# Hybrid encoder step on one core: x is loaded ahead of the first adaLN weights, the first adaLN products keep the weights stationary, and ten adaLN blocks move from the projection into attention

## The chip, the core and the metric

The kernel runs on one core of a Trainium2 chip. The metric is the device time of one execution in microseconds (us). A core has a TensorE (PE; its weight loads are listed apart as PEld), a VectorE (DVE), a ScalarE (ACT), a GpSimd (POOL) and a SyncE (SP), each with its own instruction stream, and 16 DMA engines. In this kernel SyncE and ScalarE issue all DMAs. Each of the two has its own queue: SyncE's is called q1 and ScalarE's q10 in the profile.

## What is computed

Two layers of a transformer-like trunk over 1024 prompt frames and 32 sample frames (T = 1056 columns), model width 1024. Cut to what matters here:

```python
def _trunk_layer(x, c, ...):
    mod = jax.nn.silu(c) @ w_ada + b_ada              # adaLN: c is (1, 1024), w_ada (1024, 6144)
    sh1, sc1, g1, sh2, sc2, g2 = jnp.split(mod[:, None, :], 6, axis=-1)
    h = _rmsnorm(x, norm1_g) * (1.0 + sc1) + sh1      # needs the first 2048 columns of mod
    mix, new_state = _token_mixers(h, ...)            # retention, forgetting and differential attention
    x = x + g1 * (mix @ w_out)
    h = _rmsnorm(x, norm2_g) * (1.0 + sc2) + sh2
    x = x + g2 * (jnp.square(jax.nn.relu(h @ w_up)) @ w_down)
    return x, new_state
```

There are two vectors c, one for the prompt and one for the sample frames, so mod has two columns. All is float32; big products are made in three passes of rounded parts (hi and lo).

## The kernel before

x lies in SBUF with its 1024 channels as 8 blocks of 128 partitions, T columns each. A layer goes through the phases pairs (retention), out_first, project, attend, out_proj and mlp. Weights of the big products come in units of 128x1024 float32: SyncE loads unit u with `raw_load` into one of two raw buffers, once GpSimd has released it, GpSimd splits it into hi and lo (`split`, three operations), and TensorE uses it. Each engine's order is written out by hand; the engines meet at semaphores.

**The start.** mod's first 2048 columns (16 blocks of 128, `ADA_FIRST`) are made by TensorE. `ada_nat` holds their weights, one 1 MB block for each of the 8 blocks k of the contraction. SyncE loads k = 0 to 3, two raw units, then k = 4 to 7. ScalarE issues c and its constants, a quarter of x, waits for c, computes part of silu(c), and issues the other three quarters of x (`X_PARTS` = 4), nine constants (`CONSTS`), twelve small layer tensors (`LAYER`) and `scr_rows`. Only then come, in its program, the 24 squares of x (`square`). VectorE sums them (`add`), TensorE forms three sums of means (`stat`), ScalarE turns these into inverse roots (`root`). TensorE's `ada_first` (lines 844 to 858) takes silu(c), two columns, as the stationary operand and passes the weights through as 512 moving columns: 4 products for each k, 32 in all, with a result of 2 rows by 2048. VectorE and ScalarE copy one half each to `mod_row`, and 16 transposes bring it to 128 rows by 32. VectorE adds the bias and forms the scale (lines 1995 and 2014). Then follow normalisation (`normed`, tn and h_lo on VectorE, h_hi on ScalarE) and the first projection products (line 998).

**The other adaLN blocks of layer 0** are made by VectorE. `ada_block(n)` makes 128 columns of mod with two operations over 128x1024 elements (line 1958), one for each c, each with its sum read out. 8 blocks come in the pairs phase; 24 (n = 8 to 31) stand in project, behind the 12 steps of `project` on VectorE: `ADA_PROJ` says how many after which step, and step 5 has `ADA_MID` = 9 more. Their weights come by SyncE (`back_load`) into five slots, `ada_w`, in the room of x. For that x is stored to DRAM (`scr_x`) ahead of them and loaded back in eight pieces during attention (`X_AFTER`: behind which component). A slot's next load waits for the block that used it before; `ADA_AFTER` says behind which weight unit (counted from 16) SyncE issues which of these loads. Unit 31 is that with index 15 there; behind it SyncE also issues the 34 loads of `first_loads`, the first operands of attention.

**Attention** runs over 18 components u of 13 items i each. Per item TensorE makes a score product two items ahead (line 1270), a "ring" operation of the next component (mostly line 1163, row maxima: VectorE reduces them, line 2295), and the product with the values (line 1293). The ring has three PSUM banks in rotation. The maxima of component u+1 end at item 4 of u. There VectorE makes four small operations on them (`nm`, `nm_parts`), TensorE turns them at item 6 (line 1171), VectorE copies them to `nm_row`, and ScalarE sends them by DMA to the operand of the next component's scores (line 1654, at item 9). VectorE also evacuates results at items 1, 5 and 11 (line 2365).

Of the kernel before, what the change touches and what calls it, by code (L numbers as in the profile page):

```python
# [11 lines left out]
D, FF, L = 1024, 4096, 2  # L12
TP, TS, PAST, CHUNK = 1024, 32, 256, 64
T = TP + TS
# [144 lines left out]
X_AFTER = [2, 3, 4, 5, 7, 9, 11, 12]  # L159
# [46 lines left out]
ADA_PROJ = [1, 1, 1, 1, 1, 2, 2, 2, 2, 2, 0, 0]  # L206
# [18 lines left out]
ADA_AFTER = {11: range(8, 10), 12: (10,), 13: (11,), 14: range(12, 23), 15: (23, 24), 18: (25,), 19: (26,)}  # L225
# [49 lines left out]
def build(nc, I, O):  # L275
# [96 lines left out]
    mod_row, _ = at("mod_row", [2, ADA_FIRST * 128], F32, gate_home)  # L372
# [96 lines left out]
    ada_done, mod_ps, row_kept, mod_kept = S("ada_done"), S("mod_ps"), S("row_kept"), S("mod_kept")  # L469
# [81 lines left out]

    PASSES = [(w_hi, 0), (w_lo, 0), (w_hi, 1)]
# [27 lines left out]
    with nc.Block() as block:  # L580
# [3 lines left out]
        def _(sp):  # L584
# [4 lines left out]

            def nat_load(k):  # L590

                sp.dma_start(ada_nat[:, k, :], I["w_ada_first"][k]).then_inc(nat_in[k], 16)
# [59 lines left out]
            def attend(li):  # L652
# [11 lines left out]
                for u in range(COMPS):  # L664
                    for w in loads_after(u):
                        sp.wait_ge(st, li * SLOTS + (u + 1) * NP)
                        if w == DIFFS:
                            sp.wait_ge(f_rows, (li + 1) * 32)
                        stack_load(li, w)
                    if li == 0 and u in X_AFTER:  # L670
                        k = X_AFTER.index(u)
                        sp.wait_ge(ada_done, 2 * sum(ADA_BACK))
                        sp.dma_start(x[:, k * T:(k + 1) * T], scr_x[:, k * T:(k + 1) * T]).then_inc(x_back, 16)
# [20 lines left out]
            for k in range(4):  # L694
                nat_load(k)
            raw_load(0, 0)
            raw_load(1, 1)
            for k in range(4, KB):
                nat_load(k)
# [138 lines left out]
        def _(pe):  # L838
# [5 lines left out]
            def ada_first():  # L844

                for k in range(KB):
                    pe.wait_ge(nat_in[k], 16)
                    for b in range(4):
                        last = mm(ps[0:2, b, 0:512], cond[:, k, :], ada_nat[:, k, b * 512:(b + 1) * 512], start=(k == 0), stop=(k == KB - 1))
                        if k == KB - 1 and b % 2:  # L850
                            last.then_inc(mod_ps, 1)
                pe.wait_ge(const_in, 16 * len(CONSTS))
                for g in range(GROUPS):
                    stat(0, g)
                pe.wait_ge(row_kept, 2)
                for b in range(ADA_FIRST):
                    last = turn(ps[:, 7, 2 * b:2 * b + 2], mod_row[:, 128 * b:128 * b + 128], ident[0:2, 0:2])
# [560 lines left out]
        def _(act):  # L1418
# [11 lines left out]
            for z in range(X_PARTS):  # L1430
# [1206 lines left out]
```

## Time and profile before

| | us |
|---|---|
| median of 3 runs (3330.16 to 3338.72) | 3330.84 |
| profiled execution: its own time | 3335.66 |
| its span, first to last instruction | 3333.9 |
| TensorE busy | 3226.2 (97%) |
| VectorE busy | 1703.2 (51%) |
| ScalarE busy | 983.6 (30%) |
| GpSimd busy | 961.2 (29%) |

The device time is the span and some 2 us around it. An engine's busy time says how much room it has, not what it costs: TensorE is the one with next to none, and idle time of the others costs nothing by itself. So the chain of waits is read for the places where TensorE stands behind another engine or a transfer, and the timeline there for what held that one up. The two layers run the same program except for the adaLN blocks and the x traffic of layer 0, and each other's stretches can be laid side by side.

### The profile page before, as it was taken

How to read it: one execution, taken by the hardware profiler on the slowest of the kernel's cores; microseconds unless marked ns; L12 is line 12 of the kernel's file. 1: busy time of each engine (PE TensorE's matmuls, PEld its weight loads, DVE VectorE, ACT ScalarE, POOL GpSimd, SP SyncE). 2: the span in 40 equal slices, each digit the busy share in tenths (PEclk: the TensorE clock that was granted, in tenths of full speed). 3: DMA queues.
4: the chain of work that ended last, by engine and by line, in shares of the span. 5: the costliest groups of instructions: out<-in, count | busy, mean ns of one | idle time of the engine just before them, and what ended most of it. 6: DMA issues, size and time to landing. Idle time of an engine off the chain costs nothing.

```text
span 3333.9 us, 50329 instructions
## 1 busy us (share of the span) xinstructions
PE 3226.2 (97%) x19286; PEld 2898.7 (87%) x19286; DVE 1703.2 (51%) x3073; ACT 983.6 (30%) x1770; POOL 961.2 (29%) x690
## 2 busy tenths in 40 slices
PE   6999997999999999999999999999999999999998
PEld 3988897566799999999989879966678999999997
DVE  4746375564486555555573444156546633333335
ACT  3132222675351111111232313147635311111112
POOL 1312333121232333333332125212213233333332
PEclk8999998999999999999999999999999999999999
DMA  5512476644112222222212114663321011111112
GB/s 213 180 47 94 158 244 225 132 93 97 49 45 95 77 87 75 82 88 82 83 58 79 34 50 167 194 172 78 76 66 45 26 51 44 44 44 50 44 44 72
DMA packets 135926, 307.07 MB, mean 92 GB/s; under 512 B 53852, under 2 KB 74404, under 8 KB 132816
## 3 DMA queue, kind: packets, MB, share of 16 engines
q1 hardware_dynamic: 94160, 224.39, 23.4%
q10 hardware_dynamic: 41600, 80.44, 6.8%
q8 instruction: 108, 1.77, 0.2%
q14 instruction: 58, 0.48, 0.0%
HBM read 240.14 MB, written 57.90 MB: 89 GB/s over the span
## 4 chain that ended last, share of the span: by engine, by line
PE 91%; DVE 4%; DMA 1%; ACT 1%; ACTq 1%; issue 1%; SPq 1%; POOL 0%; DVEq 0%; POOLq 0%
PE ps L1381 22%; PE ps L1352 19%; PE ps L1293 9%; PE ps L1226 8%; PE ps L1016 6%; PE ps L1206 5%; PE ps L1072 4%; PE ps L1270 3%; PE ps L1163 3%; PE ps L1328 2%; PE ps L998 2%; PE ps L1040 1%; DVE x L2231 1%; DVE tn L2046 1%; PE ps L1107 1%
## 5 line engine op out<-in xcount | busy, mean ns | idle before, releaser
L762 POOL CAST w_hi<-raw 128x1024 fp32r<-128x1024 f32 x212 | 230.7, 1088 | 1877.1 <-PEq L1387 447.2
L2231 DVE SCALAR_TENSOR_TENSOR x<-ps,mod,x 128x352 f32<-128x352 f32 (+2 forms) x768 | 353.7, 489 | 431.4 <-PE ps L1381 351.5
L1381 PE MATMUL ps<-act_hi,w_hi 128*128 128x352 f32 x1536 | 496.0, 323 | 0.0
L1381 PE MATMUL ps<-act_hi,w_lo 128*128 128x352 f32 x1536 | 492.6, 321 | 0.0
L1381 PE MATMUL ps<-act_lo,w_hi 128*128 128x352 f32 x1536 | 492.1, 320 | 0.0
L1352 PE MATMUL ps<-h_hi,w_hi 128*128 128x352 f32 x1344 | 433.5, 323 | 0.0
L1869 ACT ACTIVATE relu_b<-ps,consts 128x352 f32<-128x352 f32 x192 | 106.2, 553 | 1103.6 <-PE ps L1352 1084.5
L1352 PE MATMUL ps<-h_hi,w_lo 128*128 128x352 f32 x1344 | 430.8, 321 | 0.0
L1352 PE MATMUL ps<-h_lo,w_hi 128*128 128x352 f32 x1344 | 430.4, 320 | 0.0
L1293 PE MATMUL ps<-pT,vb 128*128 128x512 f32 (+5 forms) x1080 | 398.5, 459 | 0.0
L2295 DVE TENSOR_REDUCE pm<-ps 128x1 f32<-128x512 f32 (+4 forms) x468 | 251.3, 548 | 269.1 <-PE ps L1163 184.3
L1775 ACT ACTIVATE pT<-ps,consts 128x512 f32<-128x512 f32 (+3 forms) x432 | 246.4, 578 | 271.1 <-PE ps L1270 150.7
L2414 DVE TENSOR_TENSOR sq_b<-relu_b 128x352 f32<-128x352 f32 x192 | 137.6, 717 | 363.9 <-ACT relu_b L1869 363.9
L767 POOL TENSOR_TENSOR w_lo<-raw,w_hi 128x512 fp32r<-128x512 f32 x212 | 323.0, 1524 | 0.0
L766 POOL TENSOR_TENSOR w_lo<-raw,w_hi 128x512 fp32r<-128x512 f32 x212 | 298.2, 1406 | 37.0 <-POOL w_hi L762 37.0
L1270 PE MATMUL ps<-qb,kb 106*128 106x512 f32 (+14 forms) x660 | 289.9, 495 | 2.8 <-DMA qb<-nm_row 2.8
L1381 PEld LDWEIGHTS ps<-act_hi,w_lo 128*128 128x128 f32 x1536 | 288.5, 188 | 0.2
L1381 PEld LDWEIGHTS ps<-act_hi,w_hi 128*128 128x128 f32 x1536 | 288.2, 188 | 0.2
L1381 PEld LDWEIGHTS ps<-act_lo,w_hi 128*128 128x128 f32 x1536 | 287.9, 187 | 0.0
L1352 PEld LDWEIGHTS ps<-h_hi,w_lo 128*128 128x128 f32 x1344 | 252.5, 188 | 0.0
L1352 PEld LDWEIGHTS ps<-h_hi,w_hi 128*128 128x128 f32 x1344 | 252.1, 188 | 0.0
L1352 PEld LDWEIGHTS ps<-h_lo,w_hi 128*128 128x128 f32 x1344 | 251.9, 187 | 0.0
(223 smaller groups left out, 6124.3 us busy)
## 6 DMA issues: line engine op xcount, KB each, us to landing
raw<-in_w SPq DMA_DIRECT2D x212, 512.0 KB, 3.6
ada_next<-in_w_ada SPq DMA_DIRECT2D x48, 512.0 KB, 4.2
ada_w<-in_w_ada SPq DMA_DIRECT2D x24, 512.0 KB, 5.7
kb<-scr_k SPq DMA_DIRECT2D x36, 328.0 KB
kb<-scr_k SPq DMA_DIRECT2D x120, 82.0 KB
qb<-scr_q SPq DMA_DIRECT2D x36, 264.0 KB
ada_nat<-in_w_ada_first SPq DMA_DIRECT2D x8, 1024.0 KB, 20.8
qb<-scr_q SPq DMA_DIRECT2D x120, 66.0 KB
```

Source lines behind the costliest of these rows:

```text
L762: pool.tensor_copy(hi, raw[:, uc % 2, 0:width]).then_inc(pool_hi, 1)
L766: pool.tensor_tensor(lo[:, 0:half], raw[:, uc % 2, 0:half], hi[:, 0:half].bitcast(F32), ALU.subtract)
L767: pool.tensor_tensor(lo[:, half:width], raw[:, uc % 2, half:width], hi[:, half:width].bitcast(F32), ALU.subtract).then_inc(w_ready, 1)
L1016: last = mm(ps[:, bank, 0:GW], w[:, k * 128:(k + 1) * 128], (h_lo if low else h_hi)[:, k * T + g * GW:k * T + (g + 1) * GW], start=(k == 0 ...
L1226: last = mm(ps[:, bank, 0:GW], w[:, k * 128:(k + 1) * 128], (h_lo if low else h_hi)[:, k * T + g * GW:k * T + (g + 1) * GW], start=(k == 0 ...
L1270: last = mm(ps[0:kr, bank, c0:c0 + w], sk[0:rk, k0:k0 + kr], sq_[0:rk, q0:q0 + w], start=(y == 0), stop=(y == len(todo) - 1 and not masked ...
L1293: last = mm(ps[:, BLOCK_BANK[qb], c0:c0 + w], vb_flat[p % 2][0:kr, vt, HD * h:HD * h + 128], pT[0:kr, s % 3, z * TS:z * TS + w], start=fir ...
L1352: last = mm(ps[:, i % 6, 0:GW], w[:, b % 2, k * 128:(k + 1) * 128], (h_lo if low else h_hi)[:, k * T + g * GW:k * T + (g + 1) * GW], start ...
L1381: last = mm(ps[:, i % 6, 0:GW], w[:, k * 256 + o * 128:k * 256 + o * 128 + 128], (act_lo if low else act_hi)[:, k * T + g * GW:k * T + (g ...
L1775: A(pT[:, s % 3, 0:w], ps[:, s % 3, 0:w], ACT.Exp, bias=zero).then_inc(exped, 1)
L2231: last = v.scalar_tensor_tensor(xs, ps[:, bank, a - g * GW:b - g * GW], gs, xs, ALU.mult, ALU.add)
L2295: last = v.tensor_reduce(pm[0:n, b, t:t + 1], ps[0:n, bank, 0:w], AX.X, ALU.max, negate=True)
```

## The change

1. At the start SyncE loads the second and fourth quarter of x first, then weight blocks 0 and 2, the two raw units, blocks 4 and 6. ScalarE loads the first and third quarter of x, then weight blocks 1, 3, 5 and 7, ahead of the constants.
2. `ada_first` takes the weights as the stationary operand, a 128x128 tile at a time, and the two columns of silu(c) as the moving one: 16 products for each k, 128 in all, straight into 128 rows by 32. `mod_row`, its two copies and the 16 transposes are gone. The three `stat` products stand behind k = 6.
3. In layer 0's project the ten blocks n = 22 to 31 go; nine of 24 stay behind step 5 and one behind each of steps 0 to 4. They are made in attention, one for each of the components 0 to 9, half of it behind item 3 and half behind item 8. SyncE's loads for n = 24 to 31 are issued in attention, behind components 0 to 7, and x comes back in four pieces of two channel blocks, behind components 10 to 13, each after a wait for that component's scores.

```diff
-X_AFTER = [2, 3, 4, 5, 7, 9, 11, 12]
+X_AFTER = [10, 11, 12, 13]
...
-ADA_PROJ = [1, 1, 1, 1, 1, 2, 2, 2, 2, 2, 0, 0]
+ADA_PROJ = [1, 1, 1, 1, 1, 0, 0, 0, 0, 0, 0, 0]
...
-ADA_AFTER = {11: range(8, 10), 12: (10,), 13: (11,), 14: range(12, 23), 15: (23, 24), 18: (25,), 19: (26,)}
+ADA_AFTER = {11: range(8, 10), 12: (10,), 13: (11,), 14: range(12, 19)}
+ADA_ATT = [22 + u for u in range(10)]
+ADA_PARTS_AT = [3, 8]
...
+                    if li == 0 and u < 8:
+                        sp.wait_ge(ada_done, 2 * (19 + u) + 2)
+                        back_load(24 + u)
                     if li == 0 and u in X_AFTER:
-                        k = X_AFTER.index(u)
+                        sp.wait_ge(st, li * SLOTS + (u + 1) * NP)
                         sp.wait_ge(ada_done, 2 * sum(ADA_BACK))
-                        sp.dma_start(x[:, k * T:(k + 1) * T], scr_x[:, k * T:(k + 1) * T]).then_inc(x_back, 16)
+                        k = 2 * X_AFTER.index(u)
+                        sp.dma_start(x[:, k * T:(k + 2) * T], scr_x[:, k * T:(k + 2) * T]).then_inc(x_back, 16)
...
-            for k in range(4):
-                nat_load(k)
+            for z in range(1, X_PARTS, 2):
+                c0 = slice(z * (KB * T // X_PARTS), (z + 1) * (KB * T // X_PARTS))
+                sp.dma_start(x[:, c0], I["x"][:, c0]).then_inc(x_in[z], 16)
+            for k in range(0, 4, 2):
+                nat_load(sp, k)
             raw_load(0, 0)
             raw_load(1, 1)
-            for k in range(4, KB):
-                nat_load(k)
+            for k in range(4, KB, 2):
+                nat_load(sp, k)
...
                 for k in range(KB):
                     pe.wait_ge(nat_in[k], 16)
-                    for b in range(4):
-                        last = mm(ps[0:2, b, 0:512], cond[:, k, :], ada_nat[:, k, b * 512:(b + 1) * 512], start=(k == 0), stop=(k == KB - 1))
-                        if k == KB - 1 and b % 2:
-                            last.then_inc(mod_ps, 1)
-                pe.wait_ge(const_in, 16 * len(CONSTS))
-                for g in range(GROUPS):
-                    stat(0, g)
-                pe.wait_ge(row_kept, 2)
-                for b in range(ADA_FIRST):
-                    last = turn(ps[:, 7, 2 * b:2 * b + 2], mod_row[:, 128 * b:128 * b + 128], ident[0:2, 0:2])
+                    for b in range(ADA_FIRST):
+                        last = mm(ps[:, 7, 2 * b:2 * b + 2], ada_nat[:, k, b * 128:(b + 1) * 128], cond[:, k, :],
+                                  start=(k == 0 and b == 0), stop=(k == KB - 1), skip_group_check=True)
+                    if k == 6:
+                        pe.wait_ge(const_in, 16 * len(CONSTS))
+                        for g in range(GROUPS):
+                            stat(0, g)
                 last.then_inc(mod_ps, 1)
...
-            for z in range(X_PARTS):
+            for z in range(0, X_PARTS, 2):
                 c0 = slice(z * (KB * T // X_PARTS), (z + 1) * (KB * T // X_PARTS))
                 act.dma_start(x[:, c0], I["x"][:, c0]).then_inc(x_in[z], 16)
...
+            for k in range(1, KB, 2):
+                nat_load(act, k)
             for dst, name in CONSTS:
...
-            act.wait_ge(mod_ps, 2)
-            A(mod_row[:, D:2 * D].rearrange("p (b c) -> p b c", b=2), ps[0:2, 2:4, :], ACT.Copy).then_inc(row_kept, 1)
...
-                v.tensor_copy(mod_row[:, 0:D].rearrange("p (b c) -> p b c", b=2), ps[0:2, 0:2, :]).then_inc(row_kept, 1)
-                dve.wait_ge(mod_ps, 3)
...
+                        if li == 0 and u < len(ADA_ATT) and i in ADA_PARTS_AT:
+                            ada_block(ADA_ATT[u], ADA_PARTS_AT.index(i))
```

The order of the instructions shows it. TensorE from its start to the first projection products, before:

```order
1 L849 MATMUL ps<-ada_nat,cond 2x512 x32
2 L865 MATMUL ps<-rb,mean_of 128x352 x3
3 L857 MATMUL ps<-ident,mod_row 128x2 x16
4 L998 MATMUL ps<-w_hi,h_hi 128x384
5 L998 MATMUL ps<-w_lo,h_hi 128x384
```

And now (the first projection product is in line 1003):

```order
1 L857 MATMUL ps<-cond,ada_nat 128x2 x112
2 L870 MATMUL ps<-rb,mean_of 128x352 x3
3 L857 MATMUL ps<-cond,ada_nat 128x2 x16
4 L1003 MATMUL ps<-w_hi,h_hi 128x384
5 L1003 MATMUL ps<-w_lo,h_hi 128x384
```

The sums of squares now stand between the products of k = 0 to 6 and those of k = 7, and the transposes are gone. ScalarE's issues from its start to the first square, before (the constants' rows end in line 1437, the small layer tensors' in 1440):

```order
4 L1432 DMA x<-in_x 128x2112
5 L1435 ACTIVATE cond_e<-cond,consts 128x16
6 L1432 DMA x<-in_x 128x2112 x3
7 L1437 DMA ident<-in_c_ident 128x128
8 L1437 DMA mean_of<-in_c_mean 128x128
```

And now:

```order
4 L1437 DMA x<-in_x 128x2112
5 L1440 ACTIVATE cond_e<-cond,consts 128x16
6 L1437 DMA x<-in_x 128x2112
7 L555 DMA ada_nat<-in_w_ada_first 128x2048 x4
8 L1444 DMA ident<-in_c_ident 128x128
```

Four weight blocks take the place of two quarters of x; the 22 small DMAs behind them are the same. VectorE in attention's component 0, around item 3 (line 2299 is the row maximum, 2303 the copy to nm_row), now:

```order
304 L2299 TENSOR_REDUCE pm<-ps 128x1 x6
305 L1964 SCALAR_TENSOR_TENSOR ada_out,mod_86<-ada_w,cond_all 128x1024
306 L2299 TENSOR_REDUCE pm<-ps 32x1
307 L2316 TENSOR_TENSOR nm<-pm 128x9
308 L2317 CAST nm_hi<-nm 128x9
309 L2318 COPY nm_parts<-nm_hi 128x9
310 L2319 TENSOR_TENSOR nm_parts<-nm,nm_hi 128x9
```

The row 305 is the half block behind item 3; before, rows 304 and 306 followed each other.

## Rows read from the trace of the kernel before

**Rows 1.** Timeline (start, duration in us, engine, line, operation; idle before), the start

```profile
38.62 1.55 ACT L1458 ACTIVATE rb<-x,consts 128x352 f32<-128x352 f32 x3 [29.61 <-issue]
...
54.64 0.53 DVE L2033 TENSOR_TENSOR rb<-rb,relu_b 128x352 f32<-128x352 f32 x1 [0.23 <-ACT relu_b L1458]
...
62.48 0.19 DVE L1995 TENSOR_TENSOR mod<-ps,ada_bias 128x32 f32<-128x32 f32 x1 [4.01 <-PE ps L857]
...
66.80 0.66 PE L998 MATMUL ps<-w_hi,h_hi 128*128 128x384 f32 x1 [4.36 <-DVE h_lo L2059]
```

**Rows 2.** Timeline, three of ScalarE's DMA issues ahead of its squares

```profile
13.61 3.71 ACTq L1437 DMA_DIRECT2D qw_t<-in_c_qw  x1
...
26.75 6.67 ACTq L1440 DMA_DIRECT2D vec<-in_vec  x1
...
37.93 0.63 ACTq L1441 DMA_DIRECT2D scr_rows<-in_c_rows  x1
```

**Rows 3.** DMA queues, 0 to 8 us: SyncE's queue, packets, MB, share

```profile
q1 hardware_dynamic: 301, 2.22, 72.6%
```

**Rows 4.** Windows: busy us by engine, then granted clock, DMA share, GB/s

```profile
10.00:12.00 2.00, 2.00 (x3) 0.26 (x2) 0.00 (x0) 0.00 (x0) 0.00 (x0) 1.00 1.02 416
...
28.00:30.00 2.00, 1.04 (x2) 0.21 (x3) 0.00 (x0) 0.00 (x0) 2.00 (x2) 0.61 1.02 421
```

**Rows 5.** Timeline, TensorE's weight loads, at the low and at the high clock

```profile
52.80 0.29 PEld L865 LDWEIGHTS ps<-rb,mean_of 128*128 128x128 f32 x1 [9.45 <-issue]
...
52.80 0.50 PEld L865 LDWEIGHTS ps<-rb,mean_of 128*128 128x128 f32 x2 [9.45 <-issue]
...
640.57 0.85 PEld L1293 LDWEIGHTS ps<-pT,vb 32*128 32x128 f32 x6 [0.25 <-issue]
...
641.57 0.30 PEld L1293 LDWEIGHTS ps<-pT,vb 128*128 128x128 f32 x2
```

**Rows 6.** Chain of waits (start, us, what), end of the projection, layers 0 and 1

```profile
441.80 38.28 PE ps L1206 x216
...
571.69 0.33 SPq L608
...
2079.61 38.28 PE ps L1206 x216
...
2190.47 0.32 SPq L608
```

**Rows 7.** Timeline, SyncE's DMA issues in the projection, layer 0 and layer 1

```profile
460.03 37.80 SPq L685 DMA_DIRECT2D ada_w<-in_w_ada  x11
497.88 0.43 SPq L588 DMA_DIRECT2D raw<-in_w  x1
...
520.83 13.82 SPq L588 DMA_DIRECT2D raw<-in_w  x3
...
2130.38 0.33 SPq L608 DMA_DIRECT2D kb_first<-scr_k  x1
```

**Rows 8.** Timeline, GpSimd's split of unit 29 ends; TensorE gets unit 32

```profile
485.05 2.28 POOL L767 TENSOR_TENSOR w_lo<-raw,w_hi 128x512 fp32r<-128x512 f32 x1
...
534.29 0.66 PE L1226 MATMUL ps<-h_hi,w_hi 128*128 128x352 f32 x1 [8.26 <-POOL w_lo L767]
```

**Rows 9.** Timeline, one operation of an adaLN block; items 3 to 6 of attention's component 2

```profile
513.94 1.22 DVE L1958 SCALAR_TENSOR_TENSOR ada_out<-ada_w,cond_all 128x1024 f32<-128x1024 f32 x1
...
619.07 1.04 DVE L2295 TENSOR_REDUCE pm<-ps 128x1 f32<-128x512 f32 x2 [0.21 <-PE ps L1163]
...
620.64 0.16 DVE L2315 TENSOR_TENSOR nm_parts<-nm,nm_hi 128x9 f32<-128x9 f32 x1
...
621.99 0.39 PE L1171 MATMUL ps<-ident,nm_parts 128*18 128x128 f32 x2
```

**Rows 10.** Chain of waits, start of the product after attention, layers 0 and 1

```profile
920.57 26.07 PE ps L1072 x162
...
2537.59 26.06 PE ps L1072 x162
```

More of the change, by code:

```diff
@@ L371, in build @@
     gate_home = e
-    mod_row, _ = at("mod_row", [2, ADA_FIRST * 128], F32, gate_home)
     gate01, e = at("gate01", [128, T], F32, e)
@@ L468, in build @@
     cond_exp, cond_ready = S("cond_exp"), S("cond_ready")
-    ada_done, mod_ps, row_kept, mod_kept = S("ada_done"), S("mod_ps"), S("row_kept"), S("mod_kept")
+    ada_done, mod_ps, mod_kept = S("ada_done"), S("mod_ps"), S("mod_kept")
     lam_dot, lam_exp = S("lam_dot"), S("lam_exp")
@@ L550, in y_store, with nat_load @@
         e.dma_start(O["y"][:, k:k + 2, g * GW:(g + 1) * GW], src).then_inc(y_out, 16)
+    def nat_load(e, k):
+        e.dma_start(ada_nat[:, k, :], I["w_ada_first"][k]).then_inc(nat_in[k], 16)
     PASSES = [(w_hi, 0), (w_lo, 0), (w_hi, 1)]
@@ L588, in raw_load @@
                 sp.dma_start(raw[:, s, :], src).then_inc(raw_in[s], 16)
-            def nat_load(k):
-                sp.dma_start(ada_nat[:, k, :], I["w_ada_first"][k]).then_inc(nat_in[k], 16)
             def stack_load(li, u):
@@ L1947, in done, with ada_block @@
                 dve.drain().then_inc(dve_done, 1)
-            def ada_block(n):
+            def ada_block(n, part=None):
                 b = n + ADA_FIRST
@@ L1953, in ada_block @@
                     dve.wait_ge(cond_in, 16 if n == 0 else 32)
-                dve.wait_ge(ada_in[ADA_SLOT[n]], ADA_LOADED[n])
-                for q in range(2):
+                if part != 1:
+                    dve.wait_ge(ada_in[ADA_SLOT[n]], ADA_LOADED[n])
+                for q in range(2) if part is None else (part,):
                     if n or q:
@@ L1959, in ada_block @@
                                            accum_out=mod_of[0][:, b, q:q + 1]).then_inc(ada_done, 1)
-                if b % 24 == 23:
+                if b % 24 == 23 and part != 0:
                     a = max(b - 23, ADA_FIRST)
```

## Prediction

> **What bounds the kernel now.** I read the share of busy time first, then the timeline of the first 70 us, the queue and window views of the same stretch, the chain of waits through projection and attention of both layers, and last the timelines around the waits. TensorE is busy nearly all the time, so a part of the change counts only where TensorE stands idle, or where its order is held up. There are two such places in reach.
>
> First, the start. TensorE's first projection product runs at 66.80 us. Ahead of it is a chain that does not start with data: ScalarE's 24 squares of x begin at 38.62 [rows 1]. Until then ScalarE's sequencer is issuing DMAs. Its issues last under 0.7 us as a rule, but 3.71 us at 13.61 and 6.67 us at 26.75, and the last is issued at 37.93 [rows 2]. I read the long ones as a full queue: they stop only when the queue drains. Squares and VectorE's sums end at 55.17, the modulation is added at 62.48, and the first product follows 4.3 us later [rows 1].
>
> Second, the last third of layer 0's projection. The chain from the start of the FoX value products to the loads for attention goes from 441.80 to 571.69, 129.9 us. In layer 1 the same piece goes from 2079.61 to 2190.47, 110.9 us [rows 6]. The program is the same but for layer 0's adaLN blocks. So they cost 19.0 us there. The rows name how: SyncE issues eleven block loads, each waiting for VectorE, until 497.83, and only then unit 31's weights at 497.88 and unit 32's at 520.83 [rows 7]; TensorE waits 8.26 us for unit 32, until 534.29 [rows 8].
>
> **Part 1: fewer blocks in the projection.** Ten of 24 blocks leave. Steps 0 to 4 keep one block each and step 5 keeps nine. These cost TensorE nothing now: under the last one-block steps and the first of the nine, its 216 value products take 38.28 us in either layer [rows 6], and the gap opens after them. SyncE now waits only for block 18 before unit 31's load. By block times of 2.5 us (two operations of 1.22 us, [rows 9], and the reads after them) block 18 ends near 482, and then the load waits for a raw buffer, which GpSimd frees at 487.3 [rows 8]. That is 10.6 us earlier than 497.88. The loads for attention follow at layer 1's time, 2130.38 less the shift of 1637.81, so 492.6 [rows 6, 7]. They take 20 us, and unit 32's load goes out near 512 instead of 520.83, some 14 us ahead of TensorE's need at 526.0 (534.29 less 8.26); load and split took 13.5 us in the slow case before. What is late next is then only what layer 1 shows too. Sum: **-19.0 us**, bounds -17 and -19.5 (layer 0's splits are slower beside VectorE).
>
> **Part 2: ten blocks in attention.** Twenty operations of 1.22 us, with read and wait some 1.35 us, are put at items 3 and 8 of components 0 to 9. TensorE sets the pace there, and the question is the slack of what stands behind them on VectorE. Behind the one at item 3 stand the last row maximum, four small operations on the maxima, and TensorE's turn of them. Before, the row maxima of items 3 and 4 run from 619.07, the fourth small operation ends at 620.80, and the turn starts at 621.99 [rows 9]: slack 1.2 us. An insertion of 1.35 us, plus the maximum of item 4, which can no longer follow without a gap, uses it up and 0.3 to 0.4 us more. Behind the one at item 8 are row maxima with gaps of half a us between them, and three PSUM banks in rotation; that one is hidden. Ten times 0.36 gives **+3.6 us**. Bounds: 0 where TensorE has slack at the turn too, and 27 us, twenty times 1.35, if nothing hides anything; I take a value near the low end since the slack is read from this very place. The x reload goes from eight pieces to four, behind component 10 to 13; it is used only in component 14, a component later, each component lasting some 14 us, and the last piece has 1.1 MB: nothing. The block loads in attention take the place of the x pieces in the same queue, and are of the same size (512 against 528 KB): nothing. Attention as a whole ends at 920.57 and 2537.59 in the two layers [rows 10], so it took 348.9 and 347.1 us; the x pieces cost at most the difference.
>
> **Part 3: the start.** The loads keep their sum: x 4.33 MB, adaLN weights 8.39 MB and two raw units 1.05 MB, 13.8 MB at 416 GB/s (0.42 MB/us) [rows 4]. From about 2.5 us on that ends at 35.3 whatever the order. Now ScalarE's queue carries two quarters of x (2.16 MB) and four weight blocks (4.19 MB) ahead of the constants, where it was x alone. Before, the bulk of this queue was through near 26.5, and eleven small DMAs were still to be issued then, the one of 6.67 us first [rows 2]. With the same depth of queue eleven are left at 35.3 again. At 0.48 us each they end at 40.6; the squares start near 41 and not at 38.62. Bounds: 38.6, for a deeper queue, and 43.5, if the first of the eleven stalls by 2.7 us. So x lands earlier, by 19 us, and nobody reads it: **the squares start 2.4 us later**. SyncE's queue is issued at once and blocks nothing.
>
> TensorE's products change their form. There were 32 with 512 moving columns; now there are 128 with a 128x128 float32 stationary tile and 2 moving columns, each of them two instructions, so 256 weight loads. Their price is read from loads of this shape. At the high clock, a pair takes 0.30 us with 0.19 for one, so 0.107 us a load; six loads with 32 moving columns take 0.85 us, 0.13 each. At the low clock, before the first sum of squares, a pair takes 0.50 us against 0.29 for one, so 0.213 us [rows 5]. One block of x's dimension (32 loads) is thus 3.4 to 4.2 us at the high clock, and 6.8 at the low one. Here the Trainium skill, page "TensorE: Matmul & The Clock Gate", section "LDWEIGHTS (loading the stationary operand)", gives columns divided by 1.2 in ns at no particular clock: 107 ns for 128 columns. The high-clock pair agrees, the low-clock pair does not; by the page the low clock costs these loads nothing, which is the second rival.
>
> Which clock? The granted clock was 0.61 in the 2 us after TensorE had idled 2.8 us at 26.1 to 28.96 [rows 4]. In the new order it idles more: SyncE's queue has moved 2.22 MB by 8 us [rows 3], just its two x quarters; then block 0 comes at 13.6, and block 1 is third in ScalarE's queue, 3.2 MB at half of 0.42, so 23.3. What then follows is loads with hardly a column moving, of which the trace has no stretch long enough to see the clock under it. I take the low clock. Then blocks 1 to 6 run from 23.3 to 64.2. The three sums wait behind them in TensorE's order, 1.8 us, to 66.0. Block 7 ends at 72.8. The modulation no longer needs the copies and 16 turns; from there to the first product 4.4 us stay, so **77.2 instead of 66.80: +10.4 us**. The squares are not the bound in this case.
>
> **The sum** in the profiled execution (span 3333.9, its own time 3335.66): -19.0 + 3.6 + 10.4 = **-5 us**. That execution is 4.8 us above the median, by nothing that the change touches; on the median 3330.84 it gives **3326 us**.
>
> **Rivals.**
> High clock for the weight-stationary products. Block 6 is done near 49, and the start hangs on the squares: 41 + 16.6 (38.62 to 55.17) + 1.2 for the last sum = 58.8. Then block 7, which TensorE does after an idle of ten us and so at the low clock, 6.8: 65.6, and the first product at 70.0, +3.2. Sum -12.2: 3319 us. For it: in the old order TensorE got its high clock back after some 4 us of products. Against: those had 512 columns each.
> Loads that cost 0.107 us at either clock. The blocks then keep up with their arrival, the squares are the bound as above, and block 7 takes 3.4 us after 58.8: the first product at 66.6, -0.2, sum -15.6, 3315 us. For it is the high-clock pair, against it the low-clock pair, both in [rows 5].
> An early start of the squares. If ScalarE's queue takes all DMAs without stalls, the squares begin at 19 and end at 36; at the high clock the last product ends near 49 and the first projection product is at 54, -13: sum -28, 3303 us. Against it are the stalls of [rows 2] with no more DMAs than now.
> Slower than before: the blocks in attention are not hidden. Mechanism: VectorE at items 3 to 6 is already full, the row maxima and the new maxima go to the next component's scores by way of a DMA, and if that chain has no slack, each block half moves TensorE. All of it gives 20 times 1.35, so 27; with the start at +10.4 and -19.0, +18.4: 3349 us. It decides from a cost of 0.9 us per half on (+18 against -8.6 from the rest). Against it are the 1.2 us of slack.
> The projection gives back less. If unit 32 is still late, half of 19 us stays: 3335 us.
>
> **How the numbers follow.** Low clock 0.50, high clock 0.25, loads alike at both clocks 0.05, early squares 0.06, attention exposed 0.07, projection short 0.07. The likeliest gives 3326. A measurement of this kernel tells some 0.3%, 10 us, from no change. Faster by more: most of the high clock and the like loads (0.22, as 3319 is just over the bound and 0 to 4 us of attention decide), all early squares, and 0.10 of the low clock, where loads cost less than 0.213 or attention costs nothing: 0.38. Slower by more: the exposed attention and some of a low clock with dearer loads (0.27 each, twice the 0.13 of the six, gives +23 at the start and +8 in all, so it needs a few us of attention too): 0.10. Same: 0.52. The range 3311 to 3339 holds the two main cases with their bounds and leaves out early squares and exposed attention.
>
> **What would show it.** In the changed profile: the stretch from the FoX values to attention's loads takes 111 us, TensorE waits for no unit 32, and SyncE issues it near 512 plus the shift of the start; otherwise part 1 is wrong. The squares start at 39 to 43; at 20 would refute the full queue. The granted clock from 23 to 64 is 0.5 and a weight load pair costs 0.43; a clock of 1.0 there means the first rival. Attention of layer 0 takes 352 us, with the idle time of some tenths ahead of each turn. The forecast fails most easily on the clock, then on the depth of the queue.

## The result, and the profile of the changed kernel

| | before | changed |
|---|---|---|
| median of 20 executions each, us | 3333.73 (3330.04 to 3338.74) | 3339.09 (3335.79 to 3343.59) |
| ratio, with 95% interval | | 1.0013 (1.0007 to 1.0018) |
| profiled execution: own time, span | 3335.66, 3333.9 | 3337.51, 3335.7 |

The change costs about 5 us by the medians and 1.8 us by the two profiled spans. 3326 was forecast. The trace of the changed kernel gives the three terms of the sum one by one. In all timelines the columns are start, duration in us, engine, line, operation, tiles, and in brackets the idle time before and what ended it.

The start, timelines of TensorE and of ScalarE:

```profile
13.75 6.96 PE L857 MATMUL ps<-cond,ada_nat 128*128 128x2 f32 x32 [13.75 <-DMA ada_nat<-in_w_ada_first]
22.52 41.12 PE L857 MATMUL ps<-cond,ada_nat 128*128 128x2 f32 x192 [1.81 <-DMA ada_nat<-in_w_ada_first]
63.50 3.87 PE L870 MATMUL ps<-rb,mean_of 128*128 128x352 f32 x6
67.16 3.81 PE L857 MATMUL ps<-cond,ada_nat 128*128 128x2 f32 x32
75.39 0.66 PE L1003 MATMUL ps<-w_hi,h_hi 128*128 128x384 f32 x1 [4.42 <-DVE h_lo L2063]
...
28.82 4.90 ACTq L1447 DMA_DIRECT2D ada_bias<-in_b_ada  x1
...
41.10 0.63 ACTq L1448 DMA_DIRECT2D scr_rows<-in_c_rows  x1
...
41.78 1.55 ACT L1465 ACTIVATE rb<-x,consts 128x352 f32<-128x352 f32 x3 [32.69 <-issue]
```

The first projection product comes at 75.39 instead of 66.80 [rows 1]: +8.6. Blocks 1 to 6 of the first weights take 41.12/6 = 6.85 us each, without a gap, and the squares, which start at 41.78, end well ahead of them. Block 7, behind the three sums, takes only 3.81.

End of the projection, from the chain of waits (start, us, what) and, the last two lines, SyncE's timeline:

```profile
450.23 38.28 PE ps L1211 x216
488.51 49.77 PE ps L1231 x312
...
520.50 32.94 SPq L593 DMA_DIRECT2D raw<-in_w  x6
561.12 0.33 SPq L609 DMA_DIRECT2D kb<-scr_k  x1
```

From the FoX value products to attention's loads it is 110.9 us instead of 129.9 [rows 6], and the wait of 8.26 us for unit 32 [rows 8] is gone. So is a second one, of 5.07 us, for a row maximum behind VectorE's blocks (555.50 in the kernel before). The 24 products behind these two waits took 6.89 and 5.70 us there, against 3.88 for 24 others in between, so waits and slow products together make some 18 of the 19 us.

Attention. SyncE's, VectorE's and TensorE's timelines around component 2, then two windows (busy us of TensorE, weight loads, VectorE, ScalarE and GpSimd, with counts; then granted clock, DMA share, GB/s):

```profile
608.96 0.36 SPq L593 DMA_DIRECT2D raw<-in_w  x1
609.37 1.39 SPq L690 DMA_DIRECT2D ada_w<-in_w_ada  x2
...
617.57 1.23 DVE L1964 SCALAR_TENSOR_TENSOR ada_out<-ada_w,cond_all 128x1024 f32<-128x1024 f32 x1 [11.13 <-DMA ada_w<-in_w_ada]
...
620.00 0.58 PE L1176 MATMUL ps<-ident,nm_parts 128*18 128x128 f32 x2 [11.27 <-DVE nm_parts L2319]
...
620.00:622.00 2.00, 2.00 (x5) 0.78 (x5) 1.16 (x4) 0.00 (x0) 0.00 (x0) 0.50 0.05 12
...
628.00:632.00 4.00, 4.00 (x23) 3.27 (x23) 2.52 (x6) 2.26 (x5) 0.00 (x0) 1.00 0.34 84
```

And the chain where the product after attention starts, layers 0 and 1:

```profile
924.17 26.07 PE ps L1077 x162
...
2539.95 26.07 PE ps L1077 x162
```

Here is the new wait. VectorE comes to block 24, in component 2, at 606.4 and stands until 617.57, since SyncE has asked for its weights only at 609.37. The last row maximum stands behind it, and TensorE waits 11.27 us for the turn. After this idle time the granted clock is 0.50, the low level of 1.2 GHz, at 620 to 622, and 1.00 again from 628 on. The turns show what that adds: before, the turns of components 2 and 3 came 14.2 us apart (621.99 [rows 9] and 636.21), now 17.8 (620.00 and 637.81), 3.6 us more. TensorE's timelines, the turn of component 3 before and now:

```profile
636.21 0.39 PE L1171 MATMUL ps<-ident,nm_parts 128*18 128x128 f32 x2
...
637.81 0.38 PE L1176 MATMUL ps<-ident,nm_parts 128*18 128x128 f32 x2
```

From attention's first load (561.12) to the product behind it (924.17) it is 363.0 us, against 348.9 before [rows 6, 10]: +14.2.

So by the traces: -19.0 in the projection, +8.6 at the start and +14.2 in attention, together +3.8; the product after attention comes 3.6 us later (924.17 against 920.57). By the same point of layer 1 the lag is 2.4 us (2539.95 against 2537.59 [rows 10]). It shrinks in one place, layer 1's retention, from 3.95 us at 1838 to 2.46 at 1844 (times of the kernel before), with the same waits in both traces but not the same clock: over the 9 us around that place the granted clock is 0.62 before (1836 to 1845) and 0.81 now (1840 to 1849).

### The profile page after: what moved, and what is told of

Its sections match the earlier page's. It is cut to its first block, busy times and chain, and to the rows that moved or that the text cites. A ratio compares the mean times of both kernels' runs of the same rounds, so it can differ in the third digit from the quotient of the medians.

```text
span 3335.7 us, 50679 instructions
## 1 busy us (share of the span) xinstructions
PE 3240.2 (97%) x19462; PEld 2939.2 (88%) x19462; DVE 1692.4 (51%) x3072; ACT 983.5 (29%) x1769; POOL 960.0 (29%) x690
## 4 chain that ended last, share of the span: by engine, by line
PE 91%; DVE 4%; DMA 2%; SPq 2%; ACT 1%; issue 1%; POOL 0%; ACTq 0%; DVEq 0%; POOLq 0%; PEldq 0%
PE ps L1386 22%; PE ps L1357 19%; PE ps L1298 9%; PE ps L1231 7%; PE ps L1021 6%; PE ps L1211 5%; PE ps L1077 4%; PE ps L1275 3%; PE ps L1168 3%; PE ps L1333 2%; PE ps L1003 2%; PE ps L1045 1%; PE ps L857 1%; DVE tn L2050 1%; PE ps L1112 1%
```

## The experiments

Three questions: does each half of the change cost what its piece of the trace says; is the wait in attention a matter of where the load is issued; and what holds up the start, the products' form, their clock or the squares. Ratios are against the kernel before, executed beside each.

**The start alone, and the move alone.** The first takes the changed kernel and undoes everything of the ten blocks and the x pieces; the second takes the kernel before and does only that.

```diff
-ADA_PROJ = [1, 1, 1, 1, 1, 0, 0, 0, 0, 0, 0, 0]
+ADA_PROJ = [1, 1, 1, 1, 1, 2, 2, 2, 2, 2, 0, 0]
...
-ADA_ATT = [22 + u for u in range(10)]
...
-                        if li == 0 and u < len(ADA_ATT) and i in ADA_PARTS_AT:
-                            ada_block(ADA_ATT[u], ADA_PARTS_AT.index(i))
```

> The new start alone (load order, weight-stationary products, sums of squares behind k = 6); adaLN blocks and x pieces as in the kernel before. Theory: the changed kernel's first projection product came at 75.39 us instead of 66.80, and nothing later depends on the start, so this is 8.6 us slower than the kernel before, near 3342, and the stretch from the FoX values to attention's loads is 129.9 us again. Rival: later waits swallow part of a late start (a phase that waits for a transfer and not for TensorE); then it is under 5 us slower and the shift shrinks somewhere between 100 and 570 us.

Measured: 1.0024 (1.0014 to 1.0033), 8 us. The first projection product comes at 75.51, the FoX products at 450.51, the product after attention at 928.78: 8.7 us behind at the first two and 8.2 at the last, so next to nothing of the late start is swallowed in the end. One part of the expectation missed: the stretch from the FoX values to attention's loads is 127.3 us (to 577.76) and not 129.9, with a wait of 7.39 us for unit 32 instead of 8.26. The lag is 6.1 us there, as in the rival, and attention, at 351.0 us instead of 348.9, gives 2.1 of it back.

> The ten blocks moved into attention alone; start as in the kernel before. Theory: projection stretch 110.9 instead of 129.9 us (-19.0), in attention one wait of TensorE of some 11 us for VectorE's row maxima, which stand behind the block of component 2, whose weights are late, with some 3 us of slow products behind it, and some 2 us for the other blocks together: about -19.0 + 14.4 + 2 = -3 us against the kernel before, near 3331. Rival: the 11 us wait came from the shifted start (other overlap of transfers); then it is gone here, and the kernel is 15 us or more below the one before.

Measured: 0.9973 (0.9962 to 0.9984), -9 us; better than expected by 6 in the medians, by 3 or 4 in the trace. The product after attention comes 6.9 us ahead of the kernel before (913.63), 1.2 us of it there before the projection. TensorE's timeline:

```profile
610.65 0.58 PE L1177 MATMUL ps<-ident,nm_parts 128*18 128x128 f32 x2 [10.37 <-DVE nm_parts L2322]
```

The wait is there with the old start too, so the rival falls: it belongs to the move. The projection's piece is 110.8 us (440.61 to 551.43), attention's 362.2. Of the 19.1 us that the move gains in the one place it loses 13.3 in the other.

**Block 24's load.** First, in the changed kernel, its load and the next two are issued behind the stack load of component 3:

```diff
                     stack_load(li, u)
...
+                    if li == 0 and u == 3:
+                        sp.wait_ge(ada_done, 2 * 21 + 2)
+                        for n in (24, 25, 26):
+                            back_load(n)
...
-                    if li == 0 and u < 8:
+                    if li == 0 and 3 <= u < 8:
```

> The changed kernel with the loads of blocks 24, 25 and 26 issued behind the stack load of component 3 instead of behind those of components 2 to 7 and the raw unit; nothing else. Theory (late load): block 24's weights are asked for near 580 instead of 609 and are there before VectorE comes to them at 606; TensorE's wait of 11.3 us and the 3 us behind it go: about 14 us below the changed kernel, near 3325. Rival (the place in VectorE's order costs, not the load): the wait stays, within 3 us of the changed kernel. Second rival: the three loads, 1.5 MB, now delay the stack of component 4 or later, which gives a new wait of some us: between the two.

Measured: 0.9989 (0.9980 to 0.9998), some 8 us below the changed kernel's ratio and not 14. The wait at the turn is gone, but another has come. SyncE's timeline, a piece of the chain, and TensorE's timeline:

```profile
578.53 1.30 SPq L694 DMA_DIRECT2D ada_w<-in_w_ada  x3
...
580.56 7.97 DMA qb_first<-nm_row
...
588.58 0.79 PE L1279 MATMUL ps<-qb_first,kb_first 106*128 106x512 f32 x1 [4.35 <-DMA qb_first<-nm_row]
```

The three loads, 1.5 MB, are issued just ahead of ScalarE's two small DMAs of nm_row. These now take 7.97 us to TensorE, against 4.78 in the chain of the kernel before, and TensorE waits 4.35 us and starts again at the low clock (0.50 up to 592 us). It was the second rival, with another victim than the one it named.

So the loads go where nobody waits for a small DMA, one each behind three weight units of the projection:

```diff
-ADA_AFTER = {11: range(8, 10), 12: (10,), 13: (11,), 14: range(12, 19)}
+ADA_AFTER = {11: range(8, 10), 12: (10,), 13: (11,), 14: range(12, 19), 18: (19,), 19: (20,), 20: (21,)}
...
-                    if li == 0 and u < 8:
+                    if li == 0 and 3 <= u < 8:
```

> The changed kernel with the loads of blocks 24, 25 and 26 issued in the projection, behind the weight units with index 18, 19 and 20, one each, instead of in attention. Issued behind the stack load of component 3 they took away the wait for the row maxima but held up two small DMAs of nm_row (8.0 us from issue to use instead of 4.8), and TensorE waited 4.4 us and ran its next products at the low clock. Theory (only the late load costs, and a load collides only with what is queued near it): no wait of 11 us, first components of attention as in the kernel before, 14 us below the changed kernel, near 3325, attention of layer 0 near 349 to 351 us. Rival (VectorE's extra work in components 0 to 2 delays the chain of row maxima, nm_row and the next scores, wherever the loads stand): attention stays at 357 us as with the loads behind component 3's stack, near 3332.

Measured: 0.9983 (0.9974 to 0.9992), 10 us below the changed kernel's ratio. No wait for the turn of the row maxima is over 0.84 us, the projection's piece stays at 110.9 (452.51 to 563.41), and attention takes 353.2 us (to 916.59), 10 less and 2 to 4 more than expected. In the profiled execution the product after attention comes 7.6 us ahead of the changed kernel's. That this is not 14 has one part in attention, a wait of 1.93 us for nm_row with the granted clock at 0.50 behind it until 625 us, and one at the start, as TensorE's timeline shows:

```profile
63.45 3.87 PE L870 MATMUL ps<-rb,mean_of 128*128 128x352 f32 x6
67.11 6.83 PE L857 MATMUL ps<-cond,ada_nat 128*128 128x2 f32 x32
78.37 0.66 PE L1003 MATMUL ps<-w_hi,h_hi 128*128 128x384 f32 x1 [4.43 <-DVE h_lo L2063]
...
618.99 0.79 PE L1275 MATMUL ps<-qb,kb 106*128 106x512 f32 x1 [1.93 <-DMA qb<-nm_row]
```

Block 7 took 6.83 us in this execution, with the same start as the changed kernel. The changed kernel once more, in another set of executions:

> The changed kernel once more, on the same chip as the version above. Block 7's 32 weight loads and products took 3.8 us in one execution of it and 6.8 in one of a kernel with the same start. If the clock behind the sums differs from one execution to the next, one of the two values is seen again, and the first projection product comes at 75.4 or at 78.4; the median stays near 3339.

Measured: 1.0014 (1.0004 to 1.0025), median 3340.46. The turn of component 2 on TensorE's timeline, and the product after attention in the chain:

```profile
619.13 0.58 PE L1176 MATMUL ps<-ident,nm_parts 128*18 128x128 f32 x2 [10.26 <-DVE nm_parts L2319]
...
921.76 26.07 PE ps L1077 x162
```

In this execution attention took 360.8 us (from 560.97), so 11.9 more than before and not 14.2. The late load costs a different amount from one execution to the next: in the six traces that have it with its wait (the changed kernel twice, the move alone and the three runs on the start that follow) the wait is 9.3 to 11.3 us, and the two turns behind it come 2.3 to 3.6 us further apart than the 14.2 of the kernel before. Block 7 took 3.88 us and the first product came at 75.22; with the start alone it was 4.06 us, with the loads behind component 3 4.01. So the low clock's price in block 7 is the rarer case, seen once in five traced executions of this start.

**The form of the first products.** The changed kernel with silu(c) stationary and 512 moving columns again, `mod_row`, copies and turns included:

```diff
                 for k in range(KB):
                     pe.wait_ge(nat_in[k], 16)
-                    for b in range(ADA_FIRST):
-                        last = mm(ps[:, 7, 2 * b:2 * b + 2], ada_nat[:, k, b * 128:(b + 1) * 128], cond[:, k, :],
...
+                    for b in range(4):
+                        last = mm(ps[0:2, b, 0:512], cond[:, k, :], ada_nat[:, k, b * 512:(b + 1) * 512], start=(k == 0), stop=(k == KB - 1))
```

> The changed kernel, with the first adaLN products as before (silu(c) stationary, 512 moving columns, two rows copied and turned), in the new order of loads. Theory (the form is what costs): products follow the arrival of the weights and end before 41; the squares start at 41.8 as in the changed kernel and end 15.3 to 16.5 later, and the chain from there to the first projection product is that of the kernel before (11.6 us): 68.7 to 70 instead of 75.4, so 5.4 to 6.7 below the changed kernel. Rival (the order of loads costs and the form does not): the first product stays within 2 us of 75.4.

Measured: 0.9977 (0.9968 to 0.9986). TensorE's timeline:

```profile
22.58 25.72 PE L858 MATMUL ps<-ada_nat,cond 128*2 128x512 f32 x56 [2.69 <-DMA ada_nat<-in_w_ada_first]
53.40 3.53 PE L874 MATMUL ps<-rb,mean_of 128*128 128x352 f32 x6 [5.10 <-DVE rb L2045]
...
67.38 0.66 PE L1007 MATMUL ps<-w_hi,h_hi 128*128 128x384 f32 x1 [4.36 <-DVE h_lo L2071]
```

The same seven blocks take 25.7 us and TensorE waits for the squares, no longer the reverse. The first product comes at 67.4, 8.0 us earlier than in the changed kernel and 1.3 earlier than expected. The order of loads by itself costs 0.6 us against the kernel before; the form is the loss. The ratio is 12 us below the changed kernel's; the trace has 10.5 us at the product after attention (913.70), 8.0 of them from the start and 2.6 from attention, where the late load cost less this time.

**The squares.** All weight blocks in SyncE's queue, so that ScalarE's carries two quarters of x and the small DMAs:

```diff
-            for k in range(0, 4, 2):
+            for k in range(4):
                 nat_load(sp, k)
...
-            for k in range(1, KB, 2):
-                nat_load(act, k)
```

> The changed kernel with all eight first weight blocks in SyncE's queue, so that ScalarE issues only c, two quarters of x and the small DMAs ahead of its squares. The squares should start at 16 to 20 us instead of 41.8 and end near 36. Theory (the weight-stationary products are the bound, 6.85 us for each of seven blocks and 3.8 for the eighth): block 0 from 15.3 on, first projection product at 75 to 76 as now, no gain. Rival (the squares bind the start): first product 10 us or more earlier.

Measured: 1.0010 (1.0000 to 1.0019). The expected start of the squares, common to both readings, did not come. Timelines of ScalarE and TensorE, and the queues of 0 to 36 us (packets, MB, share of 16 engines):

```profile
22.84 3.05 ACTq L1445 DMA_DIRECT2D lam_v<-in_lam  x1
...
37.22 1.54 ACT L1463 ACTIVATE rb<-x,consts 128x352 f32<-128x352 f32 x3 [28.33 <-issue]
...
13.54 47.92 PE L857 MATMUL ps<-cond,ada_nat 128*128 128x2 f32 x224 [13.54 <-DMA ada_nat<-in_w_ada_first]
...
73.47 0.66 PE L1003 MATMUL ps<-w_hi,h_hi 128*128 128x384 f32 x1 [4.42 <-DVE h_lo L2061]
...
q1 hardware_dynamic: 1705, 11.49, 77.8%
q10 hardware_dynamic: 1691, 2.58, 19.0%
```

The squares start at 37.2, not at 16 to 20, though little is left ahead of the small DMAs. The queues suggest why: the two moved about as many packets as each other, 1705 and 1691, but 11.5 MB against 2.6; from 20 to 26 us it was 472 each, with 2.33 and 0.18 MB. I read it so: packets of the two queues take turns whatever their size, so ScalarE's small DMAs crawl beside SyncE's large ones, and its sequencer stalls, until the bulk of the other queue is through. The Trainium skill, page "DMA: Bandwidth & Descriptors", section "Queues, rings and completion order", says that each engine goes round between the queues it has work for, packet by packet; the two counts agree. The products, gapless from 13.54 to 61.3, set the end as the theory had it. The first product comes 1.9 us earlier than in the changed kernel, as the wait of 1.81 us ahead of block 1 is gone.

**The clock.** Eight more products with 512 moving columns ahead of block 1, their results unused:

```diff
+                    if k == 1:
+                        for b in range(8):
+                            mm(ps[0:2, b % 4, 0:512], cond[:, 0, :], ada_nat[:, 0, b % 4 * 512:b % 4 * 512 + 512], start=True, stop=True)
```

> The changed kernel with eight added products of 512 moving columns (results unused) ahead of block 1 of the first weights, 7 to 13 us of TensorE time near 22 us. Theory 1 (these bring the high clock and the weight-stationary stream keeps it): blocks 1 to 6 take 3.4 to 3.8 us each, end near 51, the sums follow the squares at 57, first projection product at 68 to 69. Theory 2 (the stream lets the clock fall again): the first one or two blocks take 3.4 to 3.8 us, the later ones 6.85 again, first product at 75 to 82.

Measured: 1.0027 (1.0016 to 1.0037), first product at 82.86, a little behind the range of theory 2. TensorE's timeline and windows as above:

```profile
22.44 9.53 PE L858 MATMUL ps<-ada_nat,cond 128*2 128x512 f32 x16 [1.81 <-DMA ada_nat<-in_w_ada_first]
31.91 38.93 PE L860 MATMUL ps<-cond,ada_nat 128*128 128x2 f32 x192
...
32.00:34.00 2.00, 2.00 (x19) 2.00 (x19) 0.00 (x0) 0.00 (x0) 0.00 (x0) 1.00 1.02 434
34.00:35.00 1.00, 1.00 (x8) 1.00 (x7) 0.00 (x0) 0.00 (x0) 0.00 (x0) 0.67 0.93 390
35.00:36.00 1.00, 1.00 (x6) 1.00 (x6) 0.00 (x0) 0.00 (x0) 0.00 (x0) 0.50 1.13 353
...
60.00:64.00 4.00, 4.00 (x20) 4.00 (x20) 0.00 (x0) 0.00 (x0) 0.00 (x0) 0.50 0.02 4
```

It is the mechanism of theory 2. While the clock is high, 9.5 products with their loads go through in a microsecond, 0.105 us each; by 35 us it has fallen to 0.50, with TensorE busy throughout, and it is five a microsecond, 0.2 us, to the end. All six blocks gain 2.2 us for 9.5 spent. This stream of weight loads with two moving columns behind each did not hold the high clock, though TensorE was busy without a gap.

**A version from the parts.** Ten blocks in attention with the early loads in the projection, moving form, x first on both queues, all weight blocks in SyncE's queue:

> A version made of what the runs favour: the ten blocks in attention with the loads of 24 to 26 in the projection, the first products in the form of the kernel before (512 moving columns), x first on both queues, all weight blocks in SyncE's queue. Products follow the arrival of the blocks and end near 38 us; copies, turns, modulation and normalisation follow in 9 to 11 us: first projection product near 48, 19 us before the kernel before. With -19.0 in the projection and +2 in attention: near 3298. If the squares still start at 41 (a full queue in spite of the smaller load), the first product comes at 69 and the whole is near 3318. If the blocks in attention hold up the first components, 8 us more in either case.

Measured: 0.9955 (0.9941 to 0.9969), median 3318.61. The main expectation, a first product near 48 and 3298 in all, missed, and the case named beside it, near 3318, came: the squares start at 36.40 (41 in that case), the sums wait for them, and the first product comes at 65.92, 0.9 us earlier than in the kernel before. The projection's piece is 110.9 and attention ends at 901.39, 350.4 us after its first load: here attention takes 1.5 us more than before with the ten blocks in it, and TensorE waits 0.8 us in all for the row maxima's turn. So the rival of the run with the loads in the projection, 357 us wherever they stand, falls. The case with 353.2 us differs in its waits for nm_row and the clock behind them: 1.93 us and then 0.50 there, while in the kernel before a wait of 1.78 us at the same place left the clock at 1.00. What decides between the two no run shows.

Then the squares are put ahead of the small DMAs in ScalarE's program. Three things change at once: the nine constants go behind the squares, the other thirteen small DMAs go to SyncE behind the weight blocks, and the sums stand behind k = 6. The diff shows the added lines of the first two:

```diff
+            for li in range(L):
+                for dst, name in LAYER[li]:
+                    sp.dma_start(dst, from_layer(name, li)).then_inc(layer_in, 16)
+            sp.dma_start(scr_rows, I["c_rows"]).then_inc(rows_in, 16)
...
             for i in range(24):
                 square(0, i, None, 0)
+            for dst, name in CONSTS:
+                act.dma_start(dst, I[name]).then_inc(const_in, 16)
```

> The version of the run before (ten blocks in attention with their first loads in the projection, products of 512 moving columns, all weight blocks in SyncE's queue), with the order of the small DMAs changed: ScalarE makes its 24 squares right behind its two quarters of x and issues the nine constants only then, SyncE issues the twelve small layer tensors and scr_rows behind the weight blocks, and the sums of squares stand behind k = 6. Reading under test: ScalarE's small DMAs get through only as fast as large ones of the other queue let them, until these end at 35, whatever stands ahead of them in its own queue; so squares that stand behind them in the program start at 36 to 42. Then here they start at 13 to 15 and end near 31, the products end near 44 to 46, and the first projection product comes at 54 to 56 instead of 65.9: near 3308. Rival (squares wait for x itself or for the engine, not for the issues): they start after 25 and the first product stays over 62. Second rival: the raw units of SyncE come later (its issues now last until 40 to 45), and the projection waits for them: the first product comes early and a wait of some us for a weight unit stands behind it.

Measured: 0.9916 (0.9897 to 0.9934), median 3306.17. Timelines of ScalarE and TensorE:

```profile
13.56 1.54 ACT L1466 ACTIVATE rb<-x,consts 128x352 f32<-128x352 f32 x3 [4.62 <-DMA x<-in_x]
...
40.44 2.04 PE L879 MATMUL ps<-rb,mean_of 128*128 128x352 f32 x6
42.41 3.59 PE L862 MATMUL ps<-ada_nat,cond 128*2 128x512 f32 x8
...
52.61 0.66 PE L1012 MATMUL ps<-w_hi,h_hi 128*128 128x384 f32 x1 [4.36 <-DVE h_lo L2070]
```

The squares start with x, at 13.6, and the first product comes at 52.6, 14.2 us before the kernel before and 22.8 before the changed one. Both rivals fall; no new wait for a weight unit is over 1.4 us. This version is 28 us below the kernel before by the ratio (22 to 34 by its interval). Its trace gives 14 us to the start and 17 to projection and attention together; how the start's 14 us divide among the three changes was not tried.

## Why the forecast was wrong

**Projection: right.** -19.0 was forecast and -19.0 measured. Unit 32's load was to go out near 512 plus the shift; it did at 520.50 with a shift of 8.4, and nothing new stood behind it.

**Attention: the step that failed.** The sentence "The block loads in attention take the place of the x pieces in the same queue, and are of the same size (512 against 528 KB): nothing" compared sizes and not times. The first x piece, behind component 2, was used in component 14; block 24, behind component 0, is needed in component 2. SyncE first issues, in program order, the stack loads of components 2 to 7, the values and a raw unit, 47.8 us of issues from 561.12 to 608.96. The kernel before has the same pieces with the same 47.7 us, from 571.69 [rows 6] to the raw unit at 619.38. VectorE is at block 24 after 45.3 us, so the load comes 3 us after the need, and it then takes 8.2. Term: 0 forecast, 11.3 us of wait and 3.6 us of restart at the low clock measured (10.3 and 2.3 in the second trace of the changed kernel). Both halves are tested: the wait stays with the old start, and goes when only the load is moved. I had priced the exposure of VectorE's work, and asked of the moved DMAs only how big they were.

The other term, ten times 0.36, was too high. From the turn of component 3 on, the lag behind the kernel before grows from 1.6 to 3.6 us, 2.0 for seven components: 0.1 in most, 0.9 in component 7, where VectorE also has other work of a pair and TensorE waits 0.83 us for the turn, and 0.6 in component 9. The 0.6 is not the blocks': with the start alone that component shows 0.4 without any block in it, with the move alone 0.1. So the half behind item 3 costs a tenth as a rule; the slack of [rows 9] covers it. The rival with exposed blocks decided from 0.9 per half on and is refuted. These terms, 11.3, 3.6 and 2.0, add up to 16.9 and the stretch is longer by 14.2: from attention's first load to the turn of component 1 the changed kernel is 2.3 us faster, and up to that of component 2 it saves 0.4 more. TensorE waits 6.4 us there for DMAs (qb from scr_rows and from nm_row), where the kernel before has 8.6. That gain was in no term of the forecast, and whether it comes from the x pieces that left was not tried.

**Start: near in size, by errors that partly cancel.** +10.4 was forecast, +8.6 measured. The squares came at 41.8 (forecast 41), the blocks took 6.85 us (6.8) and began 0.8 us earlier. Block 7 took 3.8 us where I had 6.8; 6.83 was seen in one execution of five. Behind the sums of 352 columns the high clock's price holds in most executions, and that I left out. The sums themselves take 3.7 us (63.50 to 67.16) where I had 1.8, and this makes up for 1.9 of the 3.0. The reason I gave for the time of the squares was only half right: the sequencer does stall at its issues, up to 4.9 us for one, but with 4.2 MB less ahead of the small DMAs the squares gained only 4.6 us. The packet counts point to the other queue's bulk, not its own, as what lets them through. The first rival, the high clock, is refuted by the stream with its wide products ahead, and the second, loads alike at both clocks, by 0.105 us a load at 1.00 and 0.2 at 0.50 in that run. My sign for the first rival, a clock of 1.0 from 23 to 64, would have misled: the changed profile reads 1.00 there, with the loads at 0.214 us. Here the Trainium skill, page "TensorE: Matmul & The Clock Gate", section "LDWEIGHTS (loading the stationary operand)", gives columns over 1.2 in ns: the high-clock stream, 0.105 us for a load with its product, agrees with its 107 ns. At the low clock the measured 0.214 us is twice that, which the page does not say; the measurement decides.

**Sum.** With 14.2 instead of 3.6 and 8.6 instead of 10.4 the same sum gives +3.8 instead of -5, and the sign is that of the result. Of the 13.1 us between 3326 and 3339.09 these terms are 8.8; 2.9 come from the median of the kernel before, 3330.84 in three executions and 3333.73 in twenty, and 1.4 are left.

**What stays open.** The medians differ by 5.4 us, the two profiled spans by 1.8. The two halves alone add up to -1 us by their ratios, with an uncertainty of some 5 us, and the whole to +4.3. Block 7 at the low clock, 3 us in one execution of five, may explain a small part. The executions that were only timed show no place, and the rest may be the spread of executions, 8 to 9 us wide for either kernel. Why the clock in layer 1's retention came up sooner in the changed kernel's trace was not tried, nor why the move alone came out some 6 us better than expected.

## What to carry to other kernels

Of a step that is moved, write for each of its DMAs two times side by side: when its queue can issue it, behind everything in program order, and when its reader comes to it. Equal bytes in the same queue say nothing about that. Put small DMAs that somebody waits for, and work behind them in an issuing engine's program, where no large transfer is in flight in any queue. And judge a form of matmul by the clock it will run at: here two moving columns instead of 512 saved nothing, since the stream did not hold the high clock.

## What was unexpected of the hardware

- The clock column of the windows reads 1.00 for the changed kernel from 14 to 70 us, while blocks 0 to 6 run at 0.214 us a load, the low clock's price. In the run with wide products ahead, where a change is recorded at 34 us, the same stream reads 0.50 behind it. So ahead of the first recorded change I take the clock from durations.
- TensorE fell from the high to the low clock while it was busy without a gap, when the weight-stationary stream had followed the wide products: 0.105 us for a load at 32 to 34 us, 0.2 from 35 us on.
- Two queues moved nearly equal numbers of packets: 1705 and 1691 in 36 us, with 11.49 and 2.58 MB. Beside the bulk transfer most issues of small DMAs took 2 to 3.4 us each, against 0.45 ahead of it, and their issuer stood with them.
- A wait of 11.3 us cost TensorE 14.9: 3.6 us went in the products after it. A short wait may cost the clock too or may not: behind 1.93 us it was at 0.50, behind 1.78 us in the kernel before it stayed at 1.00, and behind 1.07 us in the last version it was at 0.50.
